# Moving one shared on-chip buffer by 128 bytes in each partition

## The edit

A small buffer SM, allocated just before the memory that H and G share, is declared 192 instead of 160 fp32 elements wide. Nothing uses the 32 elements that are added. H begins 128 bytes later in each partition, and so do G, which begins at the same place as H, and the small buffers SILT, ALR and MK behind G. H stood 384 bytes past a multiple of 512 and now stands on one, as A and the weights do.

```diff
         self.MODT = sb("MODT", 96 + 32)
         self.RS = sb("RS", 3 * 256)
-        self.SM = sb("SM", 160)
+        self.SM = sb("SM", 192)
         over = ExitStack()
         H = over.enter_context(nc.sbuf_tensor("H", [P, 48 * S], F32R))
         self.HH, self.HL = H[:, 0:24 * S], H[:, 24 * S:]
```

## The computation

```python
def first_block(x, mem, ...):
    ...                                  # gated unit, dilated and sparse attention
    x = x + jnp.concatenate([out_a, out_b, out_c], axis=-1) @ w_out[l]
    ...                                  # cross attention on rms_norm(mem)
    h = rms_norm(x, norm_mlp[l])
    x = x + jnp.square(jax.nn.relu(h @ w_up[l])) @ w_down[l]
    return rms_norm(x, final_norm)

def second_block(x, c, ctx, ...):
    ...                                  # modulation from c: silu(cond) @ w_ada + b_ada
    ...                                  # gated linear attention, pooling branch, merge
    x = _layer_norm(DEEPNORM_ALPHA * x + gt_m * mix_lat, ...)
    ffn_lat = _swiglu(x * (1.0 + sc_f) + sh_f, w_ffn_in[layer], w_ffn_out[layer])
    return _layer_norm(DEEPNORM_ALPHA * x + gt_f * ffn_lat, ...)

def _swiglu(h, w_ffn_in, w_ffn_out):
    gate, up = jnp.split(h @ w_ffn_in, 2, axis=-1)
    return (jax.nn.silu(gate) * up) @ w_ffn_out
```

## The kernel as it stood

| what | value |
|---|---|
| median time of three runs | 3080.54 us |
| the profiled execution's own time | 3080.89 us |
| its span in the profile | 3079.4 us |
| mean granted TensorE clock | 0.988 |
| TensorE matmul busy | 2993.7 us, 97% |
| TensorE weight load busy (overlaps) | 2553.5 us, 83% |
| VectorE busy | 2178.0 us, 71% |
| ScalarE busy | 1461.0 us, 47% |
| chain of waits, by engine | TensorE 85%, VectorE 10%, ScalarE 3%, issue 2%, DMA 1% |
| matmuls on A (line 496, line 497) | 4544 each |
| matmuls on H (line 496, line 497) | 2304 each |

### Its profile

The page is one execution under the profiler, slowest core; times in us unless marked ns, Lnnn a source line. Parts: engine busy times, 40 slices in busy tenths (PEclk is TensorE's granted clock), DMA queues, the critical chain, the costliest instruction groups (busy, mean ns, idle before and its releaser), DMA issues.

```text
span 3079.4 us, 40253 instructions
## 1 busy us (share of the span) xinstructions
PE 2993.7 (97%) x16588; PEld 2553.5 (83%) x16588; DVE 2178.0 (71%) x2686; ACT 1461.0 (47%) x1953; POOL 8.5 (0%) x21
## 2 busy tenths in 40 slices
PE   8999998999999999999999999999999999999998
PEld 7877787888888888877787778888878888888886
DVE  6455766799889986778766666648888775555557
ACT  5434555544444444545454443544546444444444
POOL 0000000000000000000000000000000000000000
PEclk9989899999999999999999999999999999999999
DMA  6544233577677786556754445558656765555553
GB/s 257 189 153 182 95 137 137 198 262 264 250 259 263 280 314 219 191 213 232 262 218 161 176 170 184 218 219 327 228 182 225 282 245 186 184 191 183 186 192 110
DMA packets 106661, 648.60 MB, mean 211 GB/s; under 512 B 11856, under 2 KB 11856, under 8 KB 42352
## 3 DMA queue, kind: packets, MB, share of 16 engines
q1 hardware_dynamic: 99936, 621.86, 55.0%
q10 hardware_dynamic: 4608, 16.78, 1.4%
q0 software_dynamic: 1936, 7.41, 0.7%
HBM read 635.52 MB, written 10.49 MB: 210 GB/s over the span
## 4 chain that ended last, share of the span: by engine, by line
PE 85%; DVE 10%; ACT 3%; issue 2%; DMA 1%; SPq 0%; ACTq 0%; DVEq 0%
PE PS L496 46%; PE PS L497 23%; DVE RL L1963 3%; PE PS L534 3%; PE PS L536 3%; PE PS L535 3%; DVE G L2374 1%; ACT RH L1169 1%; PE PS L734 1%; PE PS L1024 1%; PE PS L936 1%; ACT G L1376 1%; PE PS L870 0%; PE PS L916 0%; DMA RW<-in_w_ckv 0%
## 5 line engine op out<-in xcount | busy, mean ns | idle before, releaser
L496 PE MATMUL PS<-A,RH 128*128 128x512 f32 x4544 | 1629.5, 403 | 28.5 <-DVE RL L1963 11.2
L1963 DVE TENSOR_TENSOR RL<-RW,RH 128x1024 fp32r<-128x1024 f32 x974 | 1178.4, 1222 | 559.3 <-ACT RH L1169 553.0
L1169 ACT ACTIVATE RH<-RW 128x1024 fp32r<-128x1024 f32 x974 | 1015.9, 1054 | 780.9 <-PE PS L497 634.9
L497 PE MATMUL PS<-A,RL 128*128 128x256 f32 x4544 | 1279.4, 282 | 0.0
L496 PEld LDWEIGHTS PS<-A,RH 128*128 128x128 f32 x4544 | 861.7, 190 | 245.5 <-issue 31.6
L497 PEld LDWEIGHTS PS<-A,RL 128*128 128x128 f32 x4544 | 865.6, 190 | 3.1 <-issue 2.6
L496 PE MATMUL PS<-H,RH 128*128 128x512 f32 x2304 | 814.0, 395 | 1.3 <-DVE RL L1963 1.3
L497 PE MATMUL PS<-H,RL 128*128 128x256 f32 x2304 | 651.4, 283 | 0.0
L496 PEld LDWEIGHTS PS<-H,RH 128*128 128x128 f32 x2304 | 432.8, 188 | 101.3 <-issue 1.2
L497 PEld LDWEIGHTS PS<-H,RL 128*128 128x128 f32 x2304 | 433.2, 188 | 0.4
L1176 ACT ACTIVATE LT<-PS 128x512 f32<-128x512 f32 x232 | 138.3, 596 | 346.3 <-PE PS L497 345.9
(11 more groups left out here) (253 smaller groups left out, 1598.3 us busy)
## 6 DMA issues: line engine op xcount, KB each, us to landing
RW<-in_w_fin SPq DMA_DIRECT2D x88, 1024.0 KB, 4.8
G<-in_w_ada SPq DMA_DIRECT2D x160, 512.0 KB, 5.9
RW<-in_w_up SPq DMA_DIRECT2D x64, 1024.0 KB, 4.9
RW<-in_w_down SPq DMA_DIRECT2D x64, 1024.0 KB, 5.0
RW<-in_w_fout SPq DMA_DIRECT2D x44, 1024.0 KB, 4.8
RW<-in_w_v SPq DMA_DIRECT2D x32, 1024.0 KB, 4.8
RW<-in_w_bg SPq DMA_DIRECT2D x32, 1024.0 KB, 4.9
RW<-in_w_k SPq DMA_DIRECT2D x16, 1024.0 KB, 4.8
```

What stands on the lines that cost most here:

```text
L496: t.matmul(bank[:, :], wh[:, k, cols], x, start=first and k == 0, stop=False, skip_group_check=True)
L497: done = t.matmul(bank[:, 0:256], wl[:, k, cols], x[:, 0, :], start=False, stop=last and k == 3, skip_group_check=True)
L1169: a.activation(m.high(x), m.slot(j)[:, x % 2 * HC:x % 2 * HC + HC], ACT.Copy).then_inc(s["hi"], 1)
L1963: v.tensor_tensor(m.low(x), m.slot(j)[:, x % 2 * HC:x % 2 * HC + HC], m.high(x).bitcast(F32), ALU.subtract).then_inc(s["lo"], 1)
```

## On the chip

Change in run time: -0.25%.

The changed kernel took 3072.49 us, the median of 19 runs (3062.26 to 3080.11), against 3078.28 us for the kernel before (19 runs, 3075.48 to 3087.67). The ratio is 0.9975, with a 95% interval of 0.9965 to 0.9986: faster by 5.8 us or 0.25%. The profiled execution took 3066.24 us, with a span of 3064.8 us and a mean granted clock of 0.987 (before 3079.4 us and 0.988). The order of the instructions is the same on every engine. (The kernel before has more runs here than in its table above, so its median differs a little.)

What follows compares the result with a forecast made beforehand. The prediction took TensorE, busy for 97% of the span, as the bound; 3080.5 us plus 0 on TensorE and 0 on VectorE, ScalarE and DMA gave 3080.5 us, with a range of 3075 to 3087 us.

Steps and rivals of the forecast that it cites:

- The kernel is bound by TensorE where it acts: Whole kernel: TensorE busy for 97% of the span, chain of waits 85% on it; only access durations can change.
- The kernel before holds its own control: One full-clock stretch of the matmul line reading A, then H: starts 0.353 and 0.351 us apart, so gain 0.
- The price is that of the H products alone: TensorE term: only the 2304 pairs on H are priced, at a gain of 0 each.
- G's other users do not feel the offset: Off TensorE: 128x512 vector operations take 687 to 691 ns either way, 512 KB loads 5.9 us in G; gain 0.
- The strongest way to be slower: H products on TensorE: reader-writer clashes add 0.002 us to 2304 pairs, 4.6 us, so 3085 us; slower by over 0.3%: 0.05.
- The range of 3075 to 3087 us: Whole kernel time around 3080.5 us, mostly the spread of the three times before; within 0.3% given 0.90.

## Afterwards

### Why the prediction was wrong

The main cause of the outcome: after the change, TensorE runs the last 470 us of the kernel at the fastest of its three paces, and did not before. A pace is the distance from one pair of matmuls to the next (a pair is the matmul of line 496 and that of line 497 with the same piece of the weights; eight pairs are a half tile): 0.3467, 0.3511 or 0.3533 us in streams without waits. H at 384 bytes past a multiple of 512 forces the middle one and makes the products on A that follow slow; H on such a multiple lets a fast stream go on. From the first matmul on H in the last feed forward layer to the last, it took 474.2 us before and 466.9 us in each of three profiles of the changed kernel, 7.3 us less, where the medians differ by 5.8 us and the means of all runs by 6.6 us. Either part of the move alone does not do it: the same stretch took 474.3 us with only the memory behind H moved, and 474.8 and 475.8 us with only H moved.

- *The kernel is bound by TensorE where it acts, and the change can act only through the durations of accesses.* Right. The instructions stand in the same order, and the gain is in the distance from one matmul to the next, at a granted clock of 1.00 in both kernels (2590 to 3050 us).
- *The kernel before holds its own control: in one stretch the pairs on the aligned A start 0.353 us apart and those on the offset H 0.351 us, so the change removes nothing; 2304 pairs times a gain of 0.* This is the step that failed. An operand on a multiple of 512 has two paces, 0.3467 and 0.3533 us a pair, and the stretch that was read happened to show the slow one. The fast one stood in the same trace of the kernel before, in a projection on A near 1960 us, here line 496 of that kernel:

```profile
L496 PE MATMUL PS<-A,RH x203: 392/392/395, 1929.9 to 1999.9; 128*128 128x512 f32 x102
```

  70.0 / 202 = 0.3465 us. An operand 384 bytes past has one pace between them, 0.3511; with A moved there too, all 689 undisturbed half tiles stood at it. So moving H was a gain of 0.0044 us a pair in one case and a loss of 0.0022 in the other, never 0.
- *The price is that of the H products alone.* Wrong as well, and larger. A pace is kept from stage to stage until something interrupts the stream: in the five profiles in which A and H both stand on a multiple of 512, it was the same on both sides of a border in all 50 places where no interruption lay. The middle pace of the offset H broke this: in the profiles of the kernel before and of the one with only the memory behind H moved, each of the ten A stages that followed an H stage directly was slow. In the last feed forward layer, the 80 half tiles on A that follow an H stage directly gained 4.2 us (226.1 us down to 221.9, sums of their two stages), more than the 88 on H with 3.1.
- *G's other users do not feel the offset.* Right for VectorE and the loads: 688 ns for the same sum into G in both kernels, and 5.9 us for the same load. But TensorE also reads G, in the transposes of the modulation vectors, which lie in the part of G behind H. At the transposes near 2530 us the stream went on fast in all four profiles with that part on a multiple of 512 and slow in all three with it 384 bytes past. The times show that this part's place counts once H is moved: with H alone moved the kernel took 3077.4 us in the mean of 23 runs, with the memory behind it alone 3078.4, with both 3072.9, against 3079.5 before (the 4.5 us between H alone and both have a standard error of 1.6).
- *The strongest way to be slower: H takes A's pitch, 0.002 us more for each pair.* It does happen, in stages that draw the slow pace (H alone moved: 474.8 and 475.8 us for the last layer). It was only half of the case; the other half is the fast pace.
- *The range of 3075 to 3087 us, taken from the spread of the times before.* Too narrow below: the median came out at 3072.5 us. Single times after the change reach from 3062 to 3080 us. The spread before had itself been a hint: a stage of 96 half tiles that is fast or slow as a whole is worth 96 x 0.053 = 5.1 us.

The Trainium skill, in "SBUF — State Buffer", section "Operand start alignment", asks of an fp32 operand only that it start at a multiple of 4 bytes, and calls this a matter of legality, not of speed. Both of H's places are legal by that; the runs here show that the speed of TensorE does differ between them: 0.3511 us a pair at the one, 0.3467 or 0.3533 at the other.

The Trainium skill, in "TensorE: Matmul & The Clock Gate", section "Back-to-back issue gap", says that the spacing of matmuls in a stream is set by the weight loads and the matmuls together, and gives N/2.4 + 2.5 ns for an isolated one at the higher clock, which by an estimate would make a pair of 512 and 256 columns 325 ns. The trace, a stream with a weight load for each matmul, has 346.7 ns for the best pace of such a pair, and two more paces above it; the measurement decides.

What stays open: why the place of an operand matters inside TensorE, and whether it is the distance to a multiple of 512 or to the weights that counts, since the weights were not moved. Only two places were tried, 0 and 384 bytes past a multiple of 512, so a rule by multiples of 256 would fit as well. The count at the transposes near 2530 us (4 of 4 and 3 of 3) is a correlation in seven profiles; the transposes' own operand was not moved alone, and other transposes do not follow it: after those near 1030 us, which read the same part of G, the stream was slow (0.3535 us a pair) with only the memory behind H moved and fast (0.3465) with only H moved. What decides the pace at an interruption was thus not found: the first stage of the last feed forward layer, ahead of those transposes, was fast in two of the four profiles with the part of G behind H on a multiple of 512 and in none of the three with it 384 past one.

### What to carry to other kernels

A tightly packed stream of matmuls can lock into one of a few paces, here 0.6 to 1.9% apart, and keep it over hundreds of us. So a single window is no control for "this operand costs nothing": compare the distance of starts of the same instruction in several stages and profiles before calling two buffers equal. It is worth trying to put all operands that TensorE reads in one long stream on a multiple of 512 bytes, the ones of short interludes too, and to time it: it costs a few bytes of padding, and here gave 0.2% with both moved, but nothing clear of the noise with either alone (3078.4 and 3077.4 us against 3079.5). That A and H stand alike is not enough: both 384 bytes past was slower than the kernel before, 3085.9 against 3080.1 us.

### What the runs showed of the hardware that was not expected

- The distance of half tiles takes three sharp values in undisturbed streams, 2.773, 2.809 and 2.827 us, which repeat to within 1 ns in eight profiles; but for single half tiles, the first and the last appear only while the moving operand stands on a multiple of 512 bytes, the middle one only while it stands 384 past one.
- A pace outlives a change of the buffer that is read, where both buffers stand on a multiple of 512 bytes: it was the same on both sides of 50 of 50 undisturbed borders between A and H stages.
- The place of the operand that is loaded as weights matters too: with A moved from a multiple of 512 bytes to 384 past one, a stage of 16 half tiles that loads from A went from 47.25 to 48.05 us.
